# Attention's outputs made for two heads in one run that alternates between the column halves

### What does this kernel compute?

```python
def softmax_attention(q, k, v):
    s = jnp.einsum('bqhd,bkhd->bhqk', q.astype(jnp.float32), k.astype(jnp.float32)) * ATTN_SCALE
    p = jax.nn.softmax(s, axis=-1)
    return jnp.einsum('bhqk,bkhd->bqhd', p, v.astype(jnp.float32))
...
    y_mla_x = blocked_attention(q_x, jnp.concatenate([key_c, key_x], axis=1),
                                jnp.concatenate([val_c, val_x], axis=1))
```

### What was edited?

The outputs of heads 2p and 2p + 1 are made in one run of twenty matmuls that takes a block of one head and then the same block of the other. The even head's product goes to the lower half of the partitions and the odd head's to the upper, in one bank. The run stands after the scores of head 2p + 3, ahead of the turns of head 2p + 2; that of the last pair stands at the end. The turned probabilities of four heads are kept instead of two, and ScalarE waits for an output run before it writes over them. VectorE copies the outputs of a pair at once, 128 x 128, instead of 64 x 128 for each head.

```diff
-    probs, turned = sb("probs", [P, 2, NTOK]), sb("probs_turned", [P, 2, NT, P])
+    probs, turned = sb("probs", [P, 2, NTOK]), sb("probs_turned", [P, 4, NT, P])
...
     for h in range(HEADS):
+        SMALL += [("outputs", h // 2 - 1, 0)] if h % 2 == 0 and h else []
         SMALL += [("turn", h, n) for n in range(len(TURNS))]
         SMALL += [("queries", h + 2, 0)] if h + 2 < HEADS else []
-        SMALL += [("outputs", h, 0)]
+    SMALL += [("outputs", PAIRS - 1, 0)]
...
-            def outputs(h):
-                freed(pe, "outputs", h)
-                pe.wait_ge(S["turn_done"], (h + 1) * len(TURNS))
+            def outputs(p):
+
+                freed(pe, "outputs", p)
+                pe.wait_ge(S["turn_done"], 2 * (p + 1) * len(TURNS))
                 for t in range(NT):
-                    last = nc.tensor.matmul(bank_of("outputs", h)[rows_of(h % 2), 0, :], keep.values[:, t, h * HEAD:(h + 1) * HEAD],
-                                            turned[:, h % 2, t, :], start=t == 0, stop=t == NT - 1)
+                    for h in (2 * p, 2 * p + 1):
+                        last = nc.tensor.matmul(bank_of("outputs", p)[rows_of(h % 2), 0, :], keep.values[:, t, h * HEAD:(h + 1) * HEAD],
+                                                turned[:, h % 4, t, :], start=t == 0, stop=t == NT - 1)
                 last.then_inc(S["o_mm"], 1)
...
             for h in range(HEADS):
                 if h + 1 < HEADS:
                     scores(h + 1)
+                if h % 2 == 0 and h:
+                    outputs(h // 2 - 1)
                 turn(h, 0)
                 turn(h, 1)
...
                 turn(h, 2)
                 if h + 2 < HEADS:
                     queries(h + 2)
-                outputs(h)
+            outputs(PAIRS - 1)
...
+                if h >= 4:
+
+                    act.wait_ge(S["o_mm"], h // 2 - 1)
-                nc.scalar.activation(turned[:, h % 2, a:b, :], bank_of("turn", h, n)[:, 0:b - a, :], ACT.Copy).then_inc(S["turn_done"], 1)
+                nc.scalar.activation(turned[:, h % 4, a:b, :], bank_of("turn", h, n)[:, 0:b - a, :], ACT.Copy).then_inc(S["turn_done"], 1)
...
+            def outputs(p):
+                dve.wait_ge(S["o_mm"], p + 1)
+                nc.vector.tensor_copy(keep.mixed[:, 0, p, :], bank_of("outputs", p)[:, 0, :]).then_inc(S["o_done"], 1)
...
+                if h % 2 == 0 and h:
+                    outputs(h // 2 - 1)
                 if h + 2 < HEADS:
                     queries(h + 2)
-                dve.wait_ge(S["o_mm"], h + 1)
-                nc.vector.tensor_copy(keep.mixed[rows_of(h % 2), 0, h // 2, :],
-                                      bank_of("outputs", h)[rows_of(h % 2), 0, :]).then_inc(S["o_done"], 1)
+            outputs(PAIRS - 1)
```

### What did one profiled run look like?

The page is one execution under the profiler, slowest core; times in us unless marked ns, Lnnn a source line. Parts: engine busy times, 40 slices in busy tenths (PEclk is TensorE's granted clock), DMA queues, the critical chain, the costliest instruction groups (busy, mean ns, idle before and its releaser), DMA issues. The chain is left out here.

```text
span 829.3 us, 21318 instructions; the slowest of 8 cores (809.7 to 829.3 us)
## 1 busy us (share of the span) xinstructions
PE 764.7 (92%) x9352; PEld 594.4 (72%) x9352; DVE 385.3 (46%) x619; ACT 284.8 (34%) x603; POOL 118.8 (14%) x173
## 2 busy tenths in 40 slices
PE   5956999999999789999999999997989999979996
PEld 1334877778888448999999989987544367779842
DVE  1279337660101345688888777731290033332231
ACT  2454112210110134566666655432332144420101
POOL 8214221121110311011121111000304000000000
PEclk9989899999999997999999989975699999999999
DMA  8930110001030660000000030000569291019660
GB/s 259 331 126 26 51 51 26 26 26 51 26 106 35 180 181 3 3 4 5 3 5 4 4 130 3 4 4 2 165 224 284 110 308 48 1 41 293 226 228 25
DMA packets 16895, 75.22 MB, mean 91 GB/s; under 512 B 1826, under 2 KB 2082, under 8 KB 14500
## 3 DMA queue, kind: packets, MB, share of 16 engines
q1 hardware_dynamic: 16372, 71.90, 26.9%
q10 hardware_dynamic: 432, 1.97, 0.7%
HBM read 71.37 MB, written 2.49 MB: 89 GB/s over the span
## 5 line engine op out<-in xcount | busy, mean ns | idle before, releaser
L391 PE MATMUL in_ps<-h_hi,in_hi 128*128 128x512 f32 (+1 forms) x312 | 80.6, 367 | 9.1 <-ACT h_hi L515 9.1
L391 PE MATMUL in_ps<-h_lo,in_hi 128*128 128x512 f32 (+1 forms) x312 | 79.5, 363 | 3.1 <-POOL h_lo L474 2.8
L391 PE MATMUL in_ps<-h_hi,in_lo 128*128 128x512 f32 (+1 forms) x312 | 79.4, 364 | 0.0
L391 PEld LDWEIGHTS in_ps<-h_hi,in_hi 128*128 128x128 f32 x312 | 53.1, 192 | 19.4 <-ACT h_hi L515 10.2
L391 PEld LDWEIGHTS in_ps<-h_lo,in_hi 128*128 128x128 f32 x312 | 52.7, 191 | 14.4 <-POOL h_lo L474 3.7
L391 PEld LDWEIGHTS in_ps<-h_hi,in_lo 128*128 128x128 f32 x312 | 52.8, 192 | 9.9 <-POOL in_lo L468 0.5
L468 POOL TENSOR_TENSOR in_lo<-in_raw,in_hi 128x1024 fp32r<-128x1024 f32 x13 | 32.0, 2463 | 167.7 <-ACT in_hi L488 167.7
L435 DVE COPY rk<-in_ps 128x1280 f32<-128x1280 f32 x10 | 14.9, 1491 | 75.3 <-PE in_ps L391 75.3
L488 ACT ACTIVATE in_hi<-in_raw 128x1024 fp32r<-128x1024 f32 x13 | 13.7, 1058 | 99.8 <-PE in_ps L391 95.7
L1888 PE MATMUL gb_ps<-h_own,rk 128*128 128x128 f32 (+1 forms) x352 | 39.7, 275 | 1.1 <-PEq L2050 1.1
L1888 PEld LDWEIGHTS gb_ps<-h_own,rk 128*128 128x128 f32 x352 | 39.5, 191 | 1.4 <-issue 1.4
(11 more groups left out here) (296 smaller groups left out, 1500.9 us busy)
## 6 DMA issues: line engine op xcount, KB each, us to landing
rk<-w_in_dram SPq DMA_DIRECT2D x22, 512.0 KB, 5.8
wm<-wm_dram SPq DMA_DIRECT2D x8, 1024.0 KB, 19.8
in_raw<-w_in_dram SPq DMA_DIRECT2D x16, 512.0 KB, 3.8
rk<-w_merge_dram SPq DMA_DIRECT2D x3, 2048.0 KB, 9.3
gate_raw<-w_merge_dram SPq DMA_DIRECT2D x3, 2048.0 KB, 12.7
br_w<-w_merge_dram SPq DMA_DIRECT2D x6, 1024.0 KB, 16.3
x_in<-x_dram SPq DMA_DIRECT2D x10, 512.0 KB, 23.0
po_w<-w_out_dram SPq DMA_DIRECT2D x1, 4096.0 KB, 16.5
```

The source lines that it names most:

```text
L391: last = nc.tensor.matmul(out_ps[:, b, a:e], w[:, b, k * P:(k + 1) * P], h[:, k, a:e], start=k == 0 and w is w_hi and h is hi, stop=k == K ...
```

### How fast was the old version?

| | before |
|---|---|
| time, median of 3 | 844.06 us (830.91, 844.06, 844.57) |
| profiled execution: its own time | 831.07 us |
| profiled execution: span of its slowest core | 829.3 us |
| spans of the 8 cores | 809.7 to 829.3 us |
| mean granted TensorE clock of the cores | 0.941 to 0.966 |
| TensorE matmul, busy | 764.7 us (92%) |
| TensorE weight load, busy | 594.4 us (72%) |
| VectorE, ScalarE, GpSimd, busy | 385.3, 284.8, 118.8 us |
| outputs of the attention, line 1749, TensorE busy | 20.5 us, 160 instructions |

### What was expected?

TensorE was taken to bound the attention. Six places saving 7.2 us, 1.2 us at the seventh and 7.2 us added by three pair runs gave about -1 us from 831.07: 830 us, range 826 to 845.

### What happened to the run time?

New time over old: 1.0125, so slower.

The change makes the kernel slower by 1.25%: the ratio of its time to that of the kernel before is 1.0125, with a 95% interval of 1.0084 to 1.0167. The forecast was about -0.1%.

What follows compares the result with a forecast made beforehand.

Steps and rivals of the forecast that it cites:

- That column halves overlap: Pair output runs: alternating column halves overlap, so forty instructions of a pair take some 2.4 us, not 4.7.
- The three inner runs: Pair output runs before the last: nothing hides behind them, so the three add 7.2 us.
- That the outputs were cover, and their removal opens a wait: Ahead of the next scores: outputs hid the exponentials; a 1.15 us wait leaves 1.2 us saved at each of six places.
- the seventh place: Ahead of the last head's turns, which wait 1.37 us for normalised probabilities even behind outputs: an estimated 1.2 us saved.
- The step that failed: Ahead of the next scores: TensorE stands only until exponentials and sum end, 696.74 to about 697.9 us.
- A second term: Matmuls behind the opened waits: the prediction's sum held no term for a lower clock.
- The last run of outputs: End of the attention: the last pair run replaces the run of 3.77 us at about the same length.
- The sum: Whole attention: -7.2 - 1.2 + 7.2, about -1 us.
- The prediction's way to slower: Pair runs: halves do not overlap in one bank, four runs take 2.3 us more each, about 840 us; over 2% slower: 0.04.

### Why was the prediction wrong?

The forecast was 830 us and no measurable difference. The measured time is 1.25% above the kernel before, and the range had allowed for up to 845 us only because of the spread of the timings. The main cause is the place of the pair runs. Taking the outputs away from the end of each head left bare a wait that they had covered in full: the next scores wait for ScalarE, for the exponentials and, at every second head, for a copy of keys behind them. With the copy the wait is 2.27 us, and the granted clock fell behind it at 19 of 24 places (three on each of eight cores). With nothing but that copy moved to VectorE, the changed kernel took 1.0009 of the time before (0.9972 to 1.0045). With the pair runs moved one place later, over the waits, it took 0.9858 (0.9778 to 0.9937), and its attention 72.0 us by the median of the cores, where the kernel before took 76.0 and the changed one 84.6.

**That column halves overlap was right.** It was forecast from the recurrence, where 16 alternating instructions of 64 columns took 0.69 us, that 40 of 128 columns would take about 2.4 us. They take 2.40, and 4.20 when the two heads' products do not alternate. The three inner runs were priced at 7.2 us and took 7.0. The Trainium skill, page "TensorE: Matmul & The Clock Gate", section "Part 3: Packing small matmuls — row/col tiling", says that several small matmuls can run at once in different tiles of the array. The trace agrees, with 2.40 us against 4.20.

**That the outputs were cover, and their removal opens a wait, was right.** It was forecast as 1.15 us at six places, ahead of the scores of heads 2 to 7. At the three of the six that wait only for the exponentials it measured 1.21, 1.21 and 0.74 to 0.95 us. At the seventh place, ahead of the turns of the last head, 1.2 us saved were forecast and 1.4 measured.

**The step that failed is the size of that wait at the other three places.** The prediction said that with the outputs gone TensorE stands "from 696.74 to about 697.9", until the exponentials and their sum are done. It took the exponentials for the last thing that the scores wait for. But the scores of heads 2, 4 and 6 also wait for their keys, which ScalarE copies after the exponentials: 2.48 us for two heads, of which the first 1.24 us are waited for. The row was in the trace of the kernel before, starting at 697.76, and the copy ended within 0.1 us of the outputs, so before the change no idle time pointed at it. The wait measured 2.27 us instead of 1.15: 3 x 1.1 = 3.4 us.

**A second term was missing: the clock.** The prediction priced the matmuls behind the new waits at full clock, without a reason. Behind a wait of 2.27 us the granted clock was 0.66 and 0.60 in the profile of the slowest core, and scores and turns together took 1.7 us longer (3.54 instead of 2.39 and 1.61 instead of 1.04, for one). On that core this happened at all three places, 5.0 us in all. Over all cores it happened at 19 of 24 places. When the query products of heads 2, 4 and 6 were made three times over, which kept TensorE busy for 1.3 us more of each wait, it happened at none, and the attention took 3.5 us less by the medians (80.1 to 81.3 us). The last run of outputs is another part of the same: forecast at the 3.77 us that it took on the slowest core before, it took 3.7 to 4.5 us at a clock of 0.50 to 0.63 on all cores, where six of eight had 2.37 before. The wait of 2.90 us ahead of the last turns stands in front of it, and where that wait was 0.51 us (the pair runs one place later) the last run took 2.40 us at a clock of 1.00 on all cores. The trace of before held a warning: its 3.77 us was this same work at a granted clock of 0.62.

The Trainium skill has, on the page "TensorE: Matmul & The Clock Gate", in the section "What's actually happening", the rule that activity releases the throttle and that the clock has just the levels 1.2 and 2.4 GHz. The granted clocks here agree: in the last run of outputs it was 0.50 on four cores, which is 1.2 GHz, in the kernel with the runs one place later 1.00, and the values between are means over stretches in which it changed. The same section says that the point of the change varies from run to run. With the pair runs one place later, four cores of one execution kept the clock behind the same wait of 2.27 us and four lost it.

**The sum.** On the slowest core the forecast for the attention was about -1.2 us and the measurement +7.4 (84.9 against 77.4). The difference of 8.6 is 3.4 of uncovered keys and 5.0 of clock, to within 0.2. On cores whose last run had been at full clock before, the last run adds 1.3 to 2.2 us.

**The prediction's way to slower did not happen.** It was that the halves would not overlap, at 840 us. The time came out near 840 for another reason, and only the traces tell the two apart.

### What carries over to other kernels?

Before moving work away from a place, list every wait of what comes next, not the one that ends last today. A wait that ends just as the covering work does shows no idle time, and here it was 1.1 us behind the one that was priced. A shortened run should be put over the longest wait, ahead of the consumer that waits: the same runs brought the attention from 76.0 us to 72.0 there and to 84.6 one place earlier. Idle time opened in front of matmuls is priced with the granted clock of what follows, in rows of the same kernel if it has any, since on the slowest core here the clock took more (5.0 us) than the added wait itself (3.4 us).

### What did the runs show of the hardware?

Column halves overlap to the full also in long accumulations in one bank: 40 instructions of 128 columns in 2.40 us when the two halves alternate, 4.20 us when they follow each other.

One fall of the clock cost the same wherever in the scores it lay. From the start of the scores to the keys' products behind the turns it was 4.77 to 4.79 us wherever the clock fell at the first two waits for keys in the changed kernel, and 3.10 where it did not: 1.7 us for each, though the scores themselves took anything from 3.4 to 4.08 us.

Whether the clock falls behind a wait does not depend on the wait alone. Behind waits of 0.74 to 1.21 us ahead of the scores it never fell, on any core of any kernel here. In the tail, where several waits follow each other closely, it fell behind one of 1.37 us and two of 0.34 and 0.56 on 2 of 8 cores before the change, on all 8 once the first of them was 2.90 us, and on none where it was 0.51 us. Behind 2.27 us it fell at the first such place on 3 of 8 cores in the changed kernel, on 3 of 8 without alternation, and on 4 of 8 with the runs one place later. At the second and third places it fell on 16 of 16 in the changed kernel and on 0 of 16 without alternation. The two kernels differ there in one thing, the pair run some 7 us earlier, 2.40 us long or 4.20. Whether the shorter run itself or the shifted moment of the wait makes the difference was not tried and stays open.
